# V rows of two late gathers moved between lane groups, and the warming products dropped, in a layer kernel on eight cores

## The chip, the cores and the metric

The kernel runs on 8 cores of one Trainium2 chip, with no exchange between them: each core computes 32 of the 256 output tokens. The metric is the device time of the slowest core in microseconds. Before the change it is 426.52 us (median of 3 runs, 426.01 to 427.46).

## The reference, cut to what matters

One transformer layer. Attention, a short convolution, an output projection and a normalisation make `h`, one row of 2048 numbers per token. The change touches what follows, a product-key retrieval layer (PEER):

```python
q = (xb @ w_query).reshape(PEER_BLOCK, PEER_HEADS, 2, D_HALF)
s = jnp.einsum('thcd,ckd->thck', q, sub_keys)
top_s, top_i = lax.top_k(s, PEER_TOPK)
...
best_s, best_c = lax.top_k(cand, PEER_TOPK)
idx = i1 * N_KEYS + i2                  # 16 experts of 16384 for each token and head
g = jax.nn.softmax(best_s, axis=-1)
u = expert_u[idx]
a = jax.nn.gelu(jnp.einsum('thkd,td->thk', u, xb), approximate=False)
return jnp.einsum('thk,thkd->td', g * a, expert_v[idx])
```

With 8 heads and 16 experts each, a token needs 128 rows of `expert_u` and 128 of `expert_v`, of 2048 float32 numbers each. The layer ends in `layer_norm(DEEPNORM_ALPHA * h + f)`. The input is one sequence of 256 tokens and 16 meta tokens.

## The kernel before

**Lanes and tiles.** A core has 32 tokens x 8 heads = 256 (token, head) pairs. The 128 partitions ("lanes") are 4 heads x 32 tokens; two batches of heads and 16 experts give 32 tiles (`TILES`). In tile g each lane holds one expert. In memory a u row and its v row stand side by side as one row of `peer_uv` (4096 numbers, 16 KiB), so one gather of a tile fetches 128 rows with `indirect_dma_start` from GpSimd, one row to a lane. An index beyond the table is left out by `bounds_check`, and nothing is written to that lane.

**Skipped rows.** Where two lanes of a core have the same expert, the later one (from tile 8, `KEPT`, on) is skipped: its index is pushed out of range by adding 16384, and its partner, the "owner" (tiles 2 to 24, `OWNERS`), does its share with the owner's rows. TensorE spreads the partner lane's h and gate for it (`spread_partners`, L812 to L821), and VectorE forms a second product (`share`, L1371 to L1384).

**Buffers.** Eight pairs of slots (`PAIRS`) in the big ring hold u and v of a tile; tile g takes the pair of tile g - 8, and its gather waits until that tile has been mixed (`wait_pair_free`, on the semaphore `used["v"]`). During the first half of the kernel the same ring streams the weights.

**GpSimd's queue.** The gathers of tiles 0 to 29 in order (L418 to L429), each with u and v together. Then, after `rows_ready` 3, the two last tiles (`LATE`, 30 and 31) in halves and pieces (L431 to L439): u of 30, u of 31, v of 30, the first half of v of 31, then its third and fourth quarters, each by its own index column in `late_rows`.

**VectorE's queue in the second half.** A run of lookups finds the partners and the skipped rows (to L1454); then for each owner tile g: `share(g)`, `weigh(g + 1)`, and joining the partner's weight into `mixing` (L1456). `weigh(g)` (L1366) multiplies the gathered u rows with h and sums them along the row. Tiles 26 to 31 have no share, only `weigh`.

**ScalarE's queue.** For each tile `mix(g)`: GELU of the sums (L1023), then the tile's mixing matrix, 128x32, scaled by it (L1031).

**TensorE's queue.** For each tile `mix_rows(g)` (L823 to L838): 8 products, of 384 columns (L835) and 128 columns (L837), with the mixing matrix as weights and the v rows as data, into one accumulator in PSUM. In the trace each float32 product stands as two instructions, so a tile shows x8 and x8. Ahead of it stands `spread_partners(i + 1)`. After tile 29 there are six products of 256 columns (L875) whose result is not used, the "warming products". Then tile 30, and tile 31 in three steps as its pieces land (L883, L886, L890). Then VectorE's statistics (L1463, L1465) and the normalisation, and two stores.

The order is written out by hand; there is no planner. The functions that the diff touches:

## Time and profile before

| what | value |
|---|---|
| median of 3 runs | 426.52 us |
| the profiled execution's own time | 429.14 us |
| its span (core 2, the slowest) | 427.3 us |
| spans of the eight cores | 420.9 to 427.3 us |
| TensorE matmul, busy | 326.5 us (76%) |
| VectorE, busy | 223.1 us (52%) |
| ScalarE, busy | 70.1 us (16%) |
| GpSimd, busy | 67.7 us (16%) |
| DMA, mean over the span | 322 GB/s, 137.68 MB |

The profile comes from the slowest core of one execution. Busy shares are averages over a weight-streaming half (to some 225 us, when the first gather is issued) and a gathering half, in which different resources are full. Times of instructions are microseconds from the start of the span. A "start" with a DMA named as the releaser is the moment at which the awaited transfer had landed. The page's slices are 10.7 us each.

### The profile page before, as it was taken

The numbers are of one execution on the slowest core, as the hardware profiler recorded it, in microseconds if no ns is written. First come the engines' busy times: TensorE is split into PE (matmuls) and PEld (weight loads), VectorE is DVE, ScalarE is ACT, GpSimd is POOL, SyncE is SP. The second block draws the span as 40 slices with busy tenths as digits, with TensorE's granted clock in tenths as the row PEclk, the third lists the DMA queues.
The fourth block names the chain that finished last, engine by engine and source line by source line (L and its number), as shares of the span: only waits on it lengthen the run. The fifth ranks groups of instructions, "written<-read, shape, count | busy, mean of one in ns | idle before, by whom it ended". The sixth has DMA issues, their size and how long they took to land.

```text
span 427.3 us, 5702 instructions; the slowest of 8 cores (420.9 to 427.3 us)
## 1 busy us (share of the span) xinstructions
PE 326.5 (76%) x2292; PEld 156.9 (37%) x2292; DVE 223.1 (52%) x497; ACT 70.1 (16%) x182; POOL 67.7 (16%) x45
## 2 busy tenths in 40 slices
PE   3999999999978899955767639576857676766545
PEld 1344444344334654222223419443313232322223
DVE  4523000000541401030085397999999999999563
ACT  2531000000412300000030131412111111211111
POOL 1000000000000000000006103124511351635600
PEclk9999999999969857958595767868698777766658
DMA  8999999999999999999999999999999999999950
GB/s 216 325 335 353 332 346 336 340 319 347 340 337 339 340 340 334 325 340 340 341 344 341 342 339 336 337 307 302 328 337 342 341 343 342 340 333 346 336 199 28
DMA packets 16251, 137.68 MB, mean 322 GB/s; under 512 B 2244, under 2 KB 2628, under 8 KB 4435
## 3 DMA queue, kind: packets, MB, share of 16 engines
q1 hardware_dynamic: 10832, 75.77, 52.7%
q0 software_dynamic: 5056, 61.17, 42.1%
q10 hardware_dynamic: 336, 0.37, 0.3%
q8 instruction: 18, 0.29, 0.3%
q14 instruction: 9, 0.07, 0.0%
HBM read 142.99 MB, written 0.26 MB: 335 GB/s over the span
## 4 chain that ended last, share of the span: by engine, by line
PE 48%; DMA 21%; DVE 18%; issue 8%; SPq 3%; ACT 1%; DVEq 0%; ACTq 0%; POOLq 0%
DMA big<-in_w_pq 9%; PE psum L501 7%; PE psum L493 7%; DMA big<-in_peer_uv,rows 6%; DVE big L1382 6%; PE psum L460 4%; DMA big<-in_w_wo 4%; SPq L394 3%; PE psum L820 3%; PE psum L483 3%; PE psum L660 3%; DVE big L1366 2%; PE psum L835 2%; PE psum L544 2%; PE psum L518 2%
## 5 line engine op out<-in xcount | busy, mean ns | idle before, releaser
L415 POOL DMA_INDIRECT big<-in_peer_uv,rows x30 | 49.1, 1637 | 306.1 <-DVE rows L1330 218.6
L1366 DVE SCALAR_TENSOR_TENSOR big<-big,keep,rows_sb 128x2048 f32<-128x2048 f32 x24 | 56.2, 2348 | 8.3 <-DMA big<-in_peer_uv,rows 8.3
L835 PE MATMUL psum<-big,hT 128*32 128x384 f32 x248 | 38.0, 697 | 28.8 <-DVE hT L1456 17.0
L1382 DVE SCALAR_TENSOR_TENSOR big<-big,psum 128x2048 f32<-128x2048 f32 x23 | 52.5, 2284 | 0.2
L820 PE MATMUL psum<-rows_sb,big 32*128 32x512 f32 x184 | 41.0, 820 | 0.0
L727 PE MATMUL psum<-big 128*32 128x256 f32 x256 | 24.6, 529 | 17.4 <-DMA big<-in_w_pq 16.8
L1199 DVE COPY big<-psum 128x512 f32<-128x512 f32 x1 | 0.7, 693 | 70.6 <-PE psum L518 70.6
L501 PE MATMUL psum<-big,hT 128*128 128x512 f32 x64 | 34.9, 626 | 0.0
L493 PE MATMUL psum<-big,hT 128*64 128x512 f32 x128 | 30.6, 623 | 0.0
L817 PE MATMUL psum<-big 32*128 32x128 f32 x46 | 13.9, 391 | 18.0 <-DVE big L1382 17.5
L835 PEld LDWEIGHTS psum<-big,hT 128*32 128x32 f32 x248 | 5.9, 127 | 54.9 <-DVE hT L1456 41.1
L1023 ACT ACTIVATE acted<-dot 128x2 f32<-128x2 f32 (+1 forms) x32 | 6.5, 204 | 87.5 <-DVE big L1382 67.0
L727 PEld LDWEIGHTS psum<-big 128*32 128x32 f32 x256 | 9.0, 139 | 31.1 <-DMA big<-in_w_pq 23.3
L460 PE MATMUL psum<-big 36*128 36x512 f32 (+1 forms) x18 | 15.3, 1044 | 6.5 <-DMA big<-in_rows 6.5
L837 PEld LDWEIGHTS psum<-big,hT 128*32 128x32 f32 x248 | 10.4, 147 | 20.9 <-issue 20.9
L1366 DVE SCALAR_TENSOR_TENSOR big<-big,rows_sb 128x2048 f32<-128x2048 f32 x7 | 16.0, 2286 | 3.6 <-DMA big<-in_peer_uv,rows 3.6
L817 PEld LDWEIGHTS psum<-big 32*128 32x128 f32 x46 | 8.6, 231 | 25.4 <-DVE big L1382 23.9
L503 PEld LDWEIGHTS psum<-big,hT 128*128 128x128 f32 x64 | 12.2, 190 | 15.3 <-issue 15.3
L674 PE MATMUL psum<-big 128*32 128x512 f32 x128 | 15.5, 624 | 2.1 <-DMA big<-in_w_wo 2.1
L837 PE MATMUL psum<-big,hT 128*32 128x128 f32 x248 | 16.1, 342 | 0.0
L763 PE MATMUL psum<-big 128*128 128x128 f32 x60 | 10.9, 344 | 6.3 <-DVE big L1354 6.3
L820 PEld LDWEIGHTS psum<-rows_sb,big 32*128 32x128 f32 x184 | 15.3, 234 | 0.0
(255 smaller groups left out, 437.6 us busy)
## 6 DMA issues: line engine op xcount, KB each, us to landing
big<-in_w_ch SPq DMA_DIRECT2D x16, 1024.0 KB, 22.6
big<-in_w_wo SPq DMA_DIRECT2D x16, 1024.0 KB, 26.5
big<-in_w_pq SPq DMA_DIRECT2D x16, 1024.0 KB, 32.9
big<-in_w_b SPq DMA_DIRECT2D x8, 1024.0 KB, 21.0
big<-in_w_kvq SPq DMA_DIRECT2D x8, 960.0 KB, 20.0
big<-in_w_uq SPq DMA_DIRECT2D x3, 768.0 KB, 16.8
big<-in_x_all SPq DMA_DIRECT2D x2, 1024.0 KB, 9.5
big<-in_w_uk SPq DMA_DIRECT2D x2, 1024.0 KB, 14.8
```

Source lines behind the costliest of these rows:

```text
L415: pool.indirect_dma_start(o, None, source, bass.IndirectOffsetOnAxis(ap=index, axis=0), bounds_check=pieces * N_KEYS * N_KEYS - 1, oob_is_ ...
L460: mm(ps[spread_banks[n]][:, 0:w], row_blocks[:, n * P:(n + 1) * P], row_chunks[:, 0:w], start=True, stop=True).then_inc(rows_spread, 1)
L493: last = mm(ps[which][rows_of(g, 64), :], hT[:, k, 0:64], ch_part(k, which, g), start=k == 0, stop=k == KT - 1)
L501: mm(ps[4 + t][:, :], hT[:, k, t * P:(t + 1) * P], kvq_part(k, 0, KV_RANK), start=k == 0, stop=k == KT - 1)
L674: last = mm(ps[1][rows_of(j), :], stat, slot("wo", n)[:, j * W:(j + 1) * W], start=False, stop=n == KT - 1)
L727: last = mm(ps[batch][rows_of(j), 0:2 * D_HALF], h1T[:, k % J, (k // J) * T:(k // J + 1) * T], w[:, kk, j], start=k == 0, stop=k == KT - 1)
L817: mm(partner_gates, token_rowsT[0:T, i, :], gate_table, start=True, stop=True).then_inc(partner_gate_ready, 1)
L820: last = mm(ps[4 + j][:, :], token_rowsT[rows_of(j), i, :], h1_rows[rows_of(j), j * 512:(j + 1) * 512], start=True, stop=True)
L835: mm(out_most[rows_of(j), :], mixing[:, g, :], v_part(g, j, 0, 3), start=False, stop=False)
L837: last = mm(out_rest[rows_of(j), :], mixing[:, g, :], v_part(g, j, 3, 1), start=False, stop=False)
L1366: nc.vector.scalar_tensor_tensor(out=junk if owner else slot("u", g), in0=slot("u", g), scalar=1.0 if g < KEPT else keep[:, g:g + 1], in1= ...
L1382: nc.vector.scalar_tensor_tensor(out=slot("u", g), in0=slot("u", g), scalar=1.0, in1=partner_h1, op0=ALU.mult, op1=ALU.mult, accum_out=dot ...
```

## The change

Lanes are seen as 16 groups of 8 neighbouring lanes (`LANE_GROUPS`). For each group the number of skipped rows in tiles 8 to 31 is counted, and the groups are ranked by it. The group of rank r has the group of rank 15 - r as its mate. For tile 28 the v rows of a group move to the same places in its mate if the mate skips at least 5 rows more; for tile 29 if it skips at least 13 more (`MOVED`, `MOVED_FROM_LEAD`).

- The count, the ranks and the indices are made by VectorE in four stages after owner tiles 11 to 14 (`balance`), with three sums over the lanes on TensorE in between.
- The gathers of tiles 28 and 29 are taken apart: u, then v without the moved lanes. Two further gathers fetch the moved v rows into buffers of their own (`extra_v`), one ahead of u of tile 30 and one ahead of u of tile 31; the second waits until `weigh(24)` is done, because its buffer is the scratch of the owners' `weigh`.
- ScalarE makes a second mixing matrix for 28 and 29 that is zero in the moved lanes (`stayed_mixing`).
- TensorE turns the weights of the moved lanes to the mate's lanes (`mix_extra`): a product of the 128x128 matrix of moves with the mixing matrix, a copy by ScalarE, and then the same 8 products as for a tile, for each of the two extra buffers. This stands where the warming products stood.

The core of the diff:

```diff
-            for g in range(LATE[0]):
+            for g in range(MOVED[0]):
...
+            pool.wait_ge(balance_made, 4)
+            for n, g in enumerate(MOVED):
+                wait_pair_free(pool, g)
+                gather(slot("u", g), 2, moved_rows[:, n:n + 1], gathered[g % PAIRS])
+                gather(slot("v", g), 2, moved_rows[:, len(MOVED) + n:len(MOVED) + n + 1], moved_v_landed[n])
             pool.wait_ge(rows_ready, 3)
             for i, g in enumerate(LATE):
+                if i < len(MOVED):
+                    if i:
+                        pool.wait_ge(weighed, weighed_tiles(LAST_OWNER))
+                    gather(extra_v[i], 2, moved_rows[:, 2 * len(MOVED) + i:2 * len(MOVED) + i + 1], extra_v_landed)
                 wait_pair_free(pool, g)
-                gather(slot("u", g), 2, late_rows[:, i:i + 1], late_u_landed[i])
+                gather(slot("u", g), 2, late_rows[:, i:i + 1], gathered[g % PAIRS])
...
+            def mix_extra():
+                for n, g in enumerate(MOVED):
+                    pe.wait_ge(mixing_ready, g + 1)
+                    mm(ps[4 + n][:, 0:T], moves[:, n, :], mixing[:, g, :], start=True, stop=True).then_inc(extra_turned, 1)
+                for n in range(len(MOVED)):
+                    pe.wait_ge(extra_ready, n + 1)
+                    pe.wait_ge(extra_v_landed, len(MOVED) * 16)
+                    v = extra_v[n].rearrange("p (q j n) -> p j q n", q=4, j=J)
+                    for j in range(J):
+                        mm(out_most[rows_of(j), :], extra_mixing[:, n, :], v[:, j, 0:3], start=False, stop=False)
+                    for j in range(J):
+                        mm(out_rest[rows_of(j), :], extra_mixing[:, n, :], v[:, j, 3], start=False, stop=False)
...
             for g in range(FIRST_OWNER, LATE[0]):
                 i = g - FIRST_OWNER
+                balance(i - BALANCE_AT)
...
-            for n in range(WARM_MATMULS):
-                mm(ps[2][:, 0:W // 2], ident, h1_alpha[:, 0:W // 2], start=True, stop=True)
+            mix_extra()
             mix_rows(LATE[0])
...
+                if g in MOVED:
+                    act.wait_ge(mixing_ready, g + 1)
+                    act.wait_ge(balance_made, 4)
+                    n = MOVED.index(g)
+                    nc.scalar.activation(stayed_mixing[:, n, :], mixing[:, g, :], ACT.Copy, scale=lane_stays[:, n:n + 1]
+                                         ).then_inc(stayed, 1)
+
+            def copy_extra_mixing(n):
+                act.wait_ge(extra_turned, n + 1)
+                nc.scalar.copy(extra_mixing[:, n, :], ps[4 + n][:, 0:T]).then_inc(extra_ready, 1)
...
+            def balance(stage):
+                if stage == 0:
+                    link(nc.vector.tensor_reduce(lane_skips, skipped[:, KEPT:], AX.X, ALU.add))
+                    ts(group_scaled[:, 0, :], in_group, lane_skips, None, ALU.mult).then_inc(balance_made, 1)
+                elif stage == 1:
+                    dve.wait_ge(balance_summed, 1)
+                    link(stt(out=group_key, in0=ps[3][:, 0:LANE_GROUPS], scalar=float(LANE_GROUPS), in1=slots, ...))
+                    link(stt(out=group_pair[:, 0, :], in0=group_key, ..., accum_out=lane_key))
+                    link(stt(out=group_pair[:, 0, :], in0=group_key, scalar=lane_key, ..., accum_out=lane_rank))
+                    ts(group_scaled[:, 1, :], in_group, lane_rank, float(LANE_GROUPS) / P, ...).then_inc(balance_made, 1)
...
+                elif stage == 2:
+                    dve.wait_ge(balance_summed, 2)
...
+                    for n in range(len(MOVED)):
+                        link(tt(moves[:, n, :].rearrange("p (f l) -> p f l", f=LANE_GROUPS), ...))
...
+                elif stage == 3:
+                    dve.wait_ge(balance_summed, 3)
+                    ts(moved_rows[:, 2 * len(MOVED):3 * len(MOVED)], ps[3][...], off, None, ALU.add).then_inc(balance_made, 1)
...
             for g in OWNERS:
                 share(g)
...
+                balance(g - FIRST_OWNER - BALANCE_AT)
```

The constants get two further tables of 16 and 8 columns, which say in which group a lane is and at which place.

## Rows read from the trace of the kernel before

**Rows 1.** The page's slices of the span: tenths busy of VectorE, GB/s moved.
```profile
DVE  4523000000541401030085397999999999999563
...
GB/s 216 325 335 353 332 346 336 340 319 347 340 337 339 340 340 334 325 340 340 341 344 341 342 339 336 337 307 302 328 337 342 341 343 342 340 333 346 336 199 28
```

**Rows 2.** Cores: span and mean granted clock of TensorE.
```profile
core 2: 427.3 us, clock 0.814
...
core 4: 427.0 us, clock 0.810
```

**Rows 3.** Timeline, VectorE, core 2: start us, duration us, engine, line, operation, [idle before].
```profile
398.51 2.35 DVE L1366 SCALAR_TENSOR_TENSOR big<-big,keep,rows_sb 128x2048 f32<-128x2048 f32 x1 [1.32 <-DMA big<-in_peer_uv,rows]
...
404.57 2.35 DVE L1366 SCALAR_TENSOR_TENSOR big<-big,keep,rows_sb 128x2048 f32<-128x2048 f32 x1 [3.71 <-DMA big<-in_peer_uv,rows]
...
410.25 2.35 DVE L1366 SCALAR_TENSOR_TENSOR big<-big,keep,rows_sb 128x2048 f32<-128x2048 f32 x1 [3.32 <-DMA big<-in_peer_uv,rows]
...
414.80 2.35 DVE L1366 SCALAR_TENSOR_TENSOR big<-big,keep,rows_sb 128x2048 f32<-128x2048 f32 x1
```

**Rows 4.** Windows of the tail, core 2: busy us per engine, PEclk, DMA share, GB/s.
```profile
408.00:411.00 3.00, 1.51 (x16) 0.40 (x8) 0.75 (x1) 0.00 (x0) 0.00 (x0) 0.50 0.72 293
411.00:414.00 3.00, 0.74 (x8) 0.30 (x12) 3.00 (x3) 0.52 (x2) 0.00 (x0) 0.50 0.40 158
414.00:417.00 3.00, 3.00 (x21) 1.82 (x14) 3.00 (x3) 0.52 (x2) 0.00 (x0) 0.50 0.11 45
417.00:420.00 3.00, 3.00 (x13) 2.08 (x15) 0.16 (x2) 1.81 (x3) 0.00 (x0) 0.72 0.02 8
```

**Rows 5.** The page's DMA queues: packets, MB, share of 16 engines.
```profile
q0 software_dynamic: 5056, 61.17, 42.1%
```

**Rows 6.** Timeline of the tail, TensorE, ScalarE and the statistics, core 2.
```profile
413.25 1.51 PE L835 MATMUL psum<-big,hT 128*32 128x384 f32 x8 [3.74 <-ACT hT L1031]
...
415.12 4.61 PE L875 MATMUL psum<-hT,early 128*128 128x256 f32 x12
...
417.43 0.32 ACT L1031 ACTIVATE hT<-hT,acted 128x32 f32<-128x32 f32 x1
...
419.66 0.85 PE L835 MATMUL psum<-big,hT 128*32 128x384 f32 x8
...
420.55 0.61 PE L883 MATMUL psum<-big,hT 128*32 128x256 f32 x8
...
421.45 0.57 DVE L1463 BATCH_NORM_STATS2 own_stats<-psum 128x6 f32<-128x384 f32 x1 [4.29 <-PE psum L886]
```

**Rows 7.** Timeline of the tail, VectorE and TensorE, core 4.
```profile
398.88 2.35 DVE L1366 SCALAR_TENSOR_TENSOR big<-big,keep,rows_sb 128x2048 f32<-128x2048 f32 x1
...
409.69 2.35 DVE L1366 SCALAR_TENSOR_TENSOR big<-big,keep,rows_sb 128x2048 f32<-128x2048 f32 x1 [3.66 <-DMA big<-in_peer_uv,rows]
...
412.69 1.51 PE L835 MATMUL psum<-big,hT 128*32 128x384 f32 x8 [4.08 <-ACT hT L1031]
...
421.11 0.57 DVE L1463 BATCH_NORM_STATS2 own_stats<-psum 128x6 f32<-128x384 f32 x1 [4.51 <-PE psum L886]
```

**Rows 8.** Groups by line and shape, VectorE, core 2, 225 to 428 us: busy us, mean ns.
```profile
L1377 DVE SCALAR_TENSOR_TENSOR own_h<-count,partner_f,psum 128x128 f32<-128x128 f32 x23 | 7.8, 341 | 0.0
...
L1447 DVE TENSOR_SCALAR late_rows<-row_f 128x1 uint32<-128x1 f32 x2 | 0.2, 140 | 0.0
...
L1425 DVE SCALAR_TENSOR_TENSOR row_f<-skipped,row_f 128x24 f32<-128x24 f32 x1 | 0.2, 183 | 0.0
```

**Rows 9.** Timeline, GpSimd's gathers of tiles 28, u31 and the last piece, core 2.
```profile
377.88 2.79 POOL L415 DMA_INDIRECT big<-in_peer_uv,rows  x1 [4.78 <-PE psum L837]
...
392.55 3.06 POOL L415 DMA_INDIRECT big<-in_peer_uv,late_rows  x1 [1.95 <-PE psum L837]
...
402.04 1.01 POOL L415 DMA_INDIRECT big<-in_peer_uv,late_rows  x1 [0.30 <-issue]
```

**Rows 10.** Groups by line and shape, TensorE, core 2, 225 to 428 us.
```profile
L763 PE MATMUL psum<-big 128*128 128x128 f32 x60 | 10.9, 344 | 6.3 <-DVE big L1354 6.3
```

More of the change, by code:

```diff
@@ L69 @@
 MOST_W = W - QUARTER_W
-WARM_MATMULS = 6
+LANE_GROUPS = 16
 class Columns:
@@ L138 @@
 LATE = (TILES - 2, TILES - 1)
+MOVED = (TILES - 4, TILES - 3)
+MOVED_FROM_LEAD = (5, 13)
+BALANCE_AT = 9
 KEPT, FIRST_OWNER, LAST_OWNER = 8, 2, 24
@@ L236, in build @@
         unused, token_rowsT = reuse(expert_mid, (D,), (N_OWNERS, P))
+        token_rows_end = expert_mid[:, D + N_OWNERS * P:]
         gate_table = h1T[0:T, 0, :]
         key_distance, = reuse(own_h, (4, N_KEYS))
+        moves = key_distance
+        stayed_mixing, extra_mixing, group_key, group_pair, group_scaled, lane_score = reuse(
+            hT[:, 3 * W + J * P + TILES * T + N_OWNERS * T:], (len(MOVED), T), (len(MOVED), T), (LANE_GROUPS,), (3, LANE_GROUPS),
+            (2, LANE_GROUPS), (16,))
+        lane_skips, lane_key, lane_rank, lane_mate = (lane_score[:, n:n + 1] for n in range(4))
+        lane_lead, lane_moved, lane_stays, lane_v, lane_shift = (lane_score[:, n:n + len(MOVED)] for n in (4, 6, 8, 10, 12))
+        first_extra, = reuse(token_rows_end, (D,))
+        extra_v = (first_extra, unused)
         h1_rows = rows_sb[:, 0:D]
@@ L822, in spread_partners @@
                 last.then_inc(partner_h1_ready, 1)
+            def balance(stage):
+                if stage == 1:
+                    pe.wait_ge(balance_made, 1)
+                    mm(ps[3][:, 0:LANE_GROUPS], ones[:, :], group_scaled[:, 0, :], start=True, stop=True).then_inc(balance_summed, 1)
+                elif stage == 2:
+                    pe.wait_ge(balance_made, 2)
+                    mm(ps[3][:, LANE_GROUPS:2 * LANE_GROUPS], ones[:, :], group_scaled[:, 1, :], start=True, stop=True
+                       ).then_inc(balance_summed, 1)
+                elif stage == 3:
+                    pe.wait_ge(balance_made, 3)
+                    for n in range(len(MOVED)):
+                        last = mm(ps[3][:, 2 * LANE_GROUPS + n:2 * LANE_GROUPS + n + 1], moves[:, n, :], lane_v[:, n:n + 1],
+                                  start=True, stop=True)
+                    last.then_inc(balance_summed, 1)
+                elif stage == 4:
+                    pe.wait_ge(balance_made, 4)
+            def mix_extra():
[10 more added lines that the diff above has]
+                        mm(out_rest[rows_of(j), :], extra_mixing[:, n, :], v[:, j, 3], start=False, stop=False)
             def mix_rows(g):
-                if g in OWNERS:
+                if g in MOVED:
+                    pe.wait_ge(stayed, MOVED.index(g) + 1)
+                elif g in OWNERS:
                     pe.wait_ge(mixing_joined, OWNERS.index(g) + 1)
@@ L1064, in _ @@
                 mix(g)
+                if g == MOVED[-1]:
+                    for n in range(len(MOVED)):
+                        copy_extra_mixing(n)
             deviation(5, 3)
```

58 lines of the change are left out of this document (50 added, 8 removed).

## The prediction, made before the changed kernel was timed

> **What bounds the kernel now.** I read the page's slices first. Up to about 405 us the core moves 325 to 345 GB/s (two slices near 305), and from slice 26 to 37, some 267 to 395 us, the DVE line stands at 9 [rows 1]: two resources run full beside each other, and which of them ends last must be read at the tail. The table of cores comes second: six cores end at 421.0 to 423.4 us, cores 2 and 4 at 427.3 and 427.0, so those two set the time [rows 2]. Third, VectorE's instructions on core 2. Its products with u (L1366) of tiles 27, 28 and 29 each start at a DMA's landing, at 398.51, 404.57 and 410.25; tile 31's follows without a wait [rows 3]. So from tile 27 on the transfers lead and VectorE has slack.  Fourth, the windows of the tail. They fall from 293 GB/s to 158, 45 and 8 [rows 4]: the transfers don't end together. Between 408 and 420 us 504 GB/s x 3 us = 1.51 MB moved, which 16 equal engines would have moved in 4.4 us, by 412.4; the last bytes came after 417. Some DMA engines hold more work than others.
>
> I can say why. A gather's 128 rows go to 16 lane groups of 8. I evaluated the reference's routing for its drawn inputs and applied the kernel's rule (a pair of equal experts in one core, the later one skipped). Core 2 skips 363 rows; 4096-363 = 3733 rows of 16 KiB are 61.16 MB, and the page has 61.17 [rows 5]. By group the 363 lie unevenly, 14 to 33 of 256. If each group is one DMA engine that works in order, the busiest must end tile 27 after 213 rows, tile 28 after 220, tile 29 after 228. The landings in rows 3 are 6.06 and 5.68 us apart, together 11.74 us for 15 rows: 0.78 us a row, and 340/16 GB/s gives 0.77. The busiest has 242 rows in all, the mean 233.3.
>
> Last, TensorE behind it, on core 2 [rows 6]: tile 29 mixed from 413.25 (3.0 us after its product with u started), six warming products 415.12 to 419.73, tile 30 at 419.66, tile 31's parts at 420.55, statistics at 421.45, end 5.9 us later. The warming outlasts the tile 31 weights, ready at 417.75 (417.43 + 0.32). From the start of mixing tile 29 to the statistics it is 8.2 us; core 4 has 8.42 (412.69 to 421.11), in the same order [rows 7].
>
> **The change part by part.**
> *VectorE, added.* Twenty operations: 1 ahead of the owners' loop, 2, 8, 8 and 1 after tiles 11, 12, 13 and 14. Two are 128x128 (0.34 by the nearest row), eight work on 16 or 24 columns (0.18, and about 0.08 for the five that accumulate or pass through a wait), ten on one or two columns (0.14) [rows 8]: 0.68+1.44+0.4+1.4 = 3.9, with the waits between linked ones 4.0 us. Bounds: 20 x 0.14 = 2.8 and 20 x 0.26 = 5.2. There VectorE has no gap, so all of it delays tiles 12 to 26. What hides it is the later wait for landings. On core 2 tile 27 started at 398.51; without waits tile 29 would start 2 x 2.27 later less the 1.32 that tile 27 waited: 401.7. With 4.0 added that is 405.7. On core 4 tile 27 started at 398.88 unhindered, so tile 29 could start at 403.4; with 4.0 added 407.4, and before it started at 409.69 [rows 7]. There 2.3 us are the most that any earlier landing can give.
> *Issue.* Gathers from tile 20 on are issued 4 us later, since they wait for a tile 8 earlier to be mixed. The queue hides it: tile 28 was issued at 377.88 and landed at 404.57 [rows 9]. The lightest engine has 33-14 = 19 rows, 15 us, less ahead of it than the busiest, so 26.7-15 = 12 us of queue, of which the delay takes 4. POOL has four more gathers, two split ones and two extra ones, at 1 to 3 us each. The last issue, 402.04 before, becomes about 409 at worst; its rows need to be there only by 416. I cost both at nothing. Bounds: 0, and 2 us if light engines run dry, which then fall on engines that have 4 rows to spare.
> *Order.* u of 28 and 29 now comes apart from v. Tile 29's product no longer waits for its own v, half a tile: 8 half rows x 8 KiB at 21.25 GB/s = 3.1 us, less skips. And if its group moves v of tile 28, that half is not in front either. In rows, busiest engine of core 2: 222 instead of 228, so u29 lands 4.6 us earlier, at 405.7; core 4: 221 instead of 228, 404.3. v29 (226 rows, by a group with too small a lead to move) lands on core 2 at 408.7; u31 at 231 instead of 235. The last piece comes at 237 instead of 242 rows, at about 415. The bytes are the same.
> *ScalarE.* Tiles 28 and 29 get one more scaling of 128x32, 0.32 [rows 6]: with its semaphore +0.4 us before mixing.
> *TensorE.* The small products of the four balance stages stand in its queue ahead of work that waits for VectorE anyway: nothing, at most 0.3 each. The warming goes (-4.6 us of occupation). In its place: two turns (0.34 each by the 128x128 row [rows 10]), a copy of 0.3 and semaphores, 0.85 us before the first extra product can start; then 8 products for each extra buffer (x16 in the trace), like two tiles' mixing, 1.87 each at half clock (413.25 to 415.12). So mixing tile 30 starts 1.87+0.85+3.74 = 6.5 us after tile 29's, against 6.4 before. Useful work takes the place of idle work and the chain keeps its length. If the clock is up by then, 8.3 us from tile 29's start to the statistics; if not, tiles 30 and 31 take twice as long, 9.9. I take 8.3 on core 2 and its own 8.4 on core 4, as the rows nearest to it.
> *A rule weighed.* The granted clock was 0.50 from 408 to 417 and rose inside the warming products [rows 4]. The Trainium skill (TensorE: Matmul & The Clock Gate, "Part 1: The HAM clock gate") says that the throttled state is the default and that activity releases it. By it, dropping the warming and putting a pause of 0.85 in its place may leave the tail cold; by the row, any products in that place do. By the rule the sum loses 1.6 us, rival 2 below, which stands without it.
>
> **Sum.** Core 2: u29 at 405.7 and VectorE at 405.7 agree; weights ready 405.7+3.0+0.4 = 409.1, v29 there at 408.7; statistics 409.1+8.3 = 417.4 instead of 421.45; end 423.3. Core 4: VectorE 407.4, mixing at 407.4+3.4 = 410.8 instead of 412.69; statistics 419.2 instead of 421.11; end 425.1. The others end earlier. The slowest core goes from 427.3 to 425.1, -2.2 us. The profiled execution took 429.14 (1.84 around its span) and becomes 426.9; the median of the runs, 426.52, lies 2.6 under the profiled one, and by the same difference becomes **424.3 us**. Its own range is 423.4 to 425.3.
>
> **Rivals.**
> 1. *VectorE's additions cost less than half, or core 4's lateness is this execution's only.* For it: core 2's schedule is bound by landings and by VectorE at once, core 4 alone by VectorE. Then core 2 decides, 427.3 to 423.3, -4.0: 422.5. Against it: core 4's tile 27 started with no wait at all.
> 2. *The tail of TensorE runs at half clock.* Core 4: 410.8+9.9 = 420.7, and 0.2 for the statistics' product; statistics 420.9 instead of 421.11, end 426.8, -0.5 on the slowest: 426.0. For it: the pause and the clock of 0.50. Against it: the extra products follow after under a microsecond and are more of them (32 against 12 in the rows' count).
> 3. *The laggard is not the group that the skips name, or too few leads reach 5 and 13.* Then nothing is balanced, but the split alone brings u29 3 us forward (core 4: 406.7, under VectorE's 407.4), and core 2's tile 29 mixes at 410.9 since v29 still comes at 410.3: statistics 419.1. 424.4, the forecast's time by another way. The last bytes would still come at 418.
> 4. *The extra gathers arrive late: slower.* TensorE's queue holds the extra products ahead of tiles 30 and 31, and they wait for both extra gathers. The second waits for tile 24's product with u and is issued around 396 on core 2, just ahead of u31. u31 was issued at 392.55 and its product started at 414.80, 22 us later [rows 3, 9]. If the extra one also takes 22 us, it lands at 418.3, and the statistics come 3.74+0.89+0.9 later, 423.8 instead of 421.45: +2.4, 428.9. It decides from a landing after 415.9. Against it: few of its lanes hold rows, and by rows it lands before 411.
>
> **How the numbers follow.** Forecast 0.52, rival 3 (same time) 0.08, rival 1 0.16, rival 2 0.14, rival 4 0.07, the rest unnamed 0.03. Faster or slower by 0.3% (1.3 us, about what a measurement can tell) means under 425.2 or over 427.8. Faster: nearly all of the forecast, rivals 3 and 1: 0.71. Same: rival 2 and the forecast's upper edge: 0.2. Slower: 0.09. The range holds forecast and rival 1 and reaches to rival 2: 421.8 to 426.4.
>
> **What would show it.** Tiles 12 to 15 on VectorE should take 4 us more together. Tile 29's product with u should start near 405.7 on core 2 and 407.4 on core 4, the latter with no wait for a landing. The fall of the transfers should be steeper: over 200 GB/s for three more us, nothing after 416. The extra products should start within a microsecond of tile 29's end. The prediction is wrong if the landing of u29 moves by under 2 us, if VectorE's additions exceed 5.5 us, or if the extra products wait for a gather.

## The result, and the profile of the changed kernel

The changed kernel takes 424.89 us in the median against 427.44 for the kernel before, 26 runs each. The ratio is 0.9952 with a 95% interval of 0.9935 to 0.9969, so 0.48% or 2.05 us less. The forecast was 0.52%. In some runs the cores of one die have a lower clock and take longer; the ratios and the mean spans below leave these out, the medians do not. A finer measure is used below as well: the mean of the eight core spans over the runs of a kernel. Its standard errors are 0.09 to 0.3 us, so it separates more than the slowest core does. It fell by 1.6 to 1.7 us, against the runs of the kernel before that stand beside the experiments on two other occasions.

The number fits, but a good part of the way to it does not. That is seen from the table of cores of the changed kernel, which answers to [rows 2]:

```profile
core 0: 419.7 us, clock 0.818
core 1: 423.9 us, clock 0.832
core 2: 420.4 us, clock 0.816
core 3: 422.5 us, clock 0.820
core 4: 418.4 us, clock 0.813
core 5: 422.8 us, clock 0.824
core 6: 422.2 us, clock 0.818
core 7: 420.1 us, clock 0.828
```

Cores 2 and 4, the slowest before by 3.6 us or more, are now among the quickest. Core 1 is last. The slices of the page of the changed kernel (core 1) answer to [rows 1]:

```profile
DVE  4534000000371310121058478999999999999974
...
GB/s 211 326 338 345 338 345 335 340 332 337 342 330 339 339 322 344 335 349 343 344 337 301 322 346 336 340 324 302 328 334 343 335 353 339 348 339 339 339 342 56
```

The last two slices hold 342 and 56 GB/s where 199 and 28 stood. The windows of core 1's tail show the same more closely (busy us of TensorE, its weight loads, VectorE, ScalarE and GpSimd, then clock, DMA share and GB/s), and answer to [rows 4]:

```profile
405.00:408.00 3.00, 1.34 (x28) 0.42 (x16) 2.73 (x4) 1.05 (x4) 1.32 (x1) 1.00 0.98 320
408.00:411.00 3.00, 2.22 (x28) 1.23 (x32) 0.99 (x1) 1.01 (x4) 0.00 (x0) 1.00 1.01 386
411.00:414.00 3.00, 1.35 (x28) 0.61 (x20) 3.00 (x3) 0.52 (x2) 0.00 (x0) 1.00 0.75 303
414.00:417.00 3.00, 2.22 (x24) 1.37 (x28) 0.64 (x2) 1.81 (x3) 0.00 (x0) 0.64 0.15 61
417.00:420.00 3.00, 1.81 (x26) 1.07 (x17) 1.41 (x5) 0.06 (x1) 0.00 (x0) 0.79 0.00 0
```

From 408 on 386, 303, 61 and 0 GB/s, against 293, 158, 45 and 8 on core 2 before: on this core the transfers fall more steeply, and nothing moves after 417. These are two different cores, though. On core 2 of the changed kernel the same four windows have 107, 19, 0 and 87 GB/s (the last are the stores). The clock was 1.00 up to 414 and fell to 0.64 in the window in which TensorE had waited since 412.35.

What ended last is in the timeline of core 1's tail, TensorE (start us, duration us, engine, line, operation, count, idle before), the answer to [rows 6]:

```profile
408.73 0.85 PE L901 MATMUL psum<-big,hT 128*32 128x384 f32 x8 [1.20 <-ACT hT L1103]
409.40 0.40 PE L903 MATMUL psum<-big,hT 128*32 128x128 f32 x8
409.73 0.63 PE L875 MATMUL psum<-hT,own_h 128*128 128x32 f32 x4
410.41 0.85 PE L881 MATMUL psum<-big,hT 128*32 128x384 f32 x8
...
411.95 0.40 PE L883 MATMUL psum<-big,hT 128*32 128x128 f32 x8
414.78 1.48 PE L901 MATMUL psum<-big,hT 128*32 128x384 f32 x8 [2.43 <-DMA big<-in_peer_uv,late_rows]
...
416.38 1.16 PE L949 MATMUL psum<-big,hT 128*32 128x256 f32 x8
...
417.66 0.73 PE L956 MATMUL psum<-big,hT 128*32 128x128 f32 x8
```

Tile 29 is mixed at 408.73 and the turns (L875) follow. The extra products (L881) start 0.6 us after tile 29's last product and are done at 412.35. Then tile 30 waits 2.43 us for its v rows, which land at 414.78, and its products take 1.48 us, since the clock had fallen.

VectorE on the same core shows who waits for a landing there, the answer to [rows 3]:

```profile
405.38 2.35 DVE L1442 SCALAR_TENSOR_TENSOR big<-big,keep,rows_sb 128x2048 f32<-128x2048 f32 x1
...
410.01 2.35 DVE L1442 SCALAR_TENSOR_TENSOR big<-big,keep,rows_sb 128x2048 f32<-128x2048 f32 x1 [2.28 <-DMA big<-in_peer_uv,late_rows]
412.29 2.35 DVE L1442 SCALAR_TENSOR_TENSOR big<-big,keep,rows_sb 128x2048 f32<-128x2048 f32 x1
...
418.00 0.57 DVE L1585 BATCH_NORM_STATS2 own_stats<-psum 128x6 f32<-128x384 f32 x1 [3.36 <-PE psum L952]
```

Tile 29's product (405.38) no longer waits, tile 30's waits 2.28 us, tile 31's follows it, and the statistics start at 418.00.

**Where the slowest core comes from.** There are two sources. The first belongs to a single execution. VectorE's first product with a partner's row (L1382 before, L1458 after) is the first step of the owners' loop. On core 4 of the kernel before it starts here, and ahead of it stands a copy of tile scores that waited for TensorE:

```profile
247.47 0.42 DVE L1296 COPY hT<-psum 128x256 f32<-128x256 f32 x1 [5.34 <-PE psum L743]
...
283.10 2.29 DVE L1382 SCALAR_TENSOR_TENSOR big<-big,psum 128x2048 f32<-128x2048 f32 x1
```

The same two on core 4 of the changed kernel:

```profile
239.69 0.42 DVE L1375 COPY hT<-psum 128x256 f32<-128x256 f32 x1
...
275.30 2.29 DVE L1458 SCALAR_TENSOR_TENSOR big<-big,psum 128x2048 f32<-128x2048 f32 x1
```

Core 4 came to the loop 7.8 us earlier, all of it already there at the copy, before anything that the change touches. Over 90 executions of the kernel before (those of the experiments' sets that the ratios use) core 4 is the slowest in 6 only, and lies 0.3 us under the mean of the eight. Over the eight cores, the start of that product and the span of the core:

| core | 0 | 1 | 2 | 3 | 4 | 5 | 6 | 7 |
|---|---|---|---|---|---|---|---|---|
| before: loop starts | 279.4 | 277.9 | 281.0 | 275.0 | 283.1 | 276.9 | 277.0 | 275.8 |
| before: span | 422.4 | 422.5 | 427.3 | 421.0 | 427.0 | 423.4 | 420.9 | 421.5 |
| after: loop starts | 274.6 | 281.7 | 276.9 | 278.1 | 275.3 | 279.8 | 279.8 | 277.0 |
| after: span | 419.7 | 423.9 | 420.4 | 422.5 | 418.4 | 422.8 | 422.2 | 420.1 |

The correlation is 0.88 before and 0.93 after; in the profiled executions of the experiments it lies between 0.25 and 0.93.

The second source lasts. By core, the span less the mean of the eight, over those 90 executions of the kernel before and over 37 of the changed kernel (standard errors 0.15 to 0.3):

| core | 0 | 1 | 2 | 3 | 4 | 5 | 6 | 7 |
|---|---|---|---|---|---|---|---|---|
| before, us | -1.1 | -0.6 | +2.0 | -0.1 | -0.3 | +1.1 | -0.3 | -0.7 |
| after, us | +0.5 | +0.3 | -0.7 | +0.9 | -0.2 | +0.6 | -0.9 | -0.5 |

Core 2 is the slowest in 41 of the 90, and in 3 of the 37. It does not come to the loop late as a rule (0.4 us after the mean over 13 profiled executions, standard error 0.5), so most of this lateness seems to arise behind the loop's start. The change takes it away: core 2's span falls by 4.2 to 4.4 us in the mean, the others' by 0.2 to 2.7. Of core 2's 4.1 us above the mean in the profile before, about half was lasting, and core 4's 3.8 was that execution's.

### The profile page after: what moved, and what is told of

It is laid out like the page before. It is cut to its first block, busy times and chain, and to the rows that moved or that the text cites. A ratio compares the mean times of both kernels' runs of the same rounds, so it can differ in the third digit from the quotient of the medians.

```text
span 423.9 us, 5806 instructions; the slowest of 8 cores (418.4 to 423.9 us)
## 1 busy us (share of the span) xinstructions
PE 325.0 (77%) x2324; PEld 155.2 (37%) x2324; DVE 225.9 (53%) x521; ACT 71.1 (17%) x186; POOL 71.0 (17%) x49
## 3 DMA queue, kind: packets, MB, share of 16 engines
q0 software_dynamic: 5632, 61.63, 42.9%
## 4 chain that ended last, share of the span: by engine, by line
PE 43%; DVE 21%; DMA 19%; issue 11%; SPq 4%; ACT 1%; POOL 1%; DVEq 0%; ACTq 0%; POOLq 0%
DMA big<-in_w_pq 9%; PE psum L522 7%; PE psum L530 7%; DVE big L1458 7%; DMA big<-in_peer_uv,late_rows 4%; DMA big<-in_w_wo 4%; PE psum L489 4%; SPq L414 4%; PE psum L512 3%; PE psum L689 3%; PE psum L849 3%; DVE big L1442 2%; PE psum L547 2%; PE psum L573 2%; DMA big<-in_rows 2%
## 5 line engine op out<-in xcount | busy, mean ns | idle before, releaser
L435 POOL DMA_INDIRECT big<-in_peer_uv,rows x28 | 43.8, 1564 | 304.5 <-DVE rows L1409 220.7
L1458 DVE SCALAR_TENSOR_TENSOR big<-big,psum 128x2048 f32<-128x2048 f32 x23 | 52.5, 2284 | 0.2
L849 PE MATMUL psum<-rows_sb,big 32*128 32x512 f32 x184 | 42.0, 838 | 0.0
L522 PE MATMUL psum<-big,hT 128*64 128x512 f32 x128 | 31.5, 638 | 0.0
L703 PE MATMUL psum<-big 128*32 128x512 f32 x128 | 16.4, 651 | 3.0 <-DMA big<-in_w_wo 3.0
L792 PE MATMUL psum<-big 128*128 128x128 f32 x60 | 9.9, 320 | 6.9 <-DVE big L1433 6.9
```

The costliest lines, as they stand in the source:

```text
L435: pool.indirect_dma_start(o, None, source, bass.IndirectOffsetOnAxis(ap=index, axis=0), bounds_check=pieces * N_KEYS * N_KEYS - 1, oob_is_ ...
L522: last = mm(ps[which][rows_of(g, 64), :], hT[:, k, 0:64], ch_part(k, which, g), start=k == 0, stop=k == KT - 1)
L849: last = mm(ps[4 + j][:, :], token_rowsT[rows_of(j), i, :], h1_rows[rows_of(j), j * 512:(j + 1) * 512], start=True, stop=True)
L1458: nc.vector.scalar_tensor_tensor(out=slot("u", g), in0=slot("u", g), scalar=1.0, in1=partner_h1, op0=ALU.mult, op1=ALU.mult, accum_out=dot ...
```

## The experiments

Twelve runs in three sets of four (1 to 4, 5 to 8, 9 to 12), each set on a chip of its own with its own runs of the kernel before; the last set's chip was slower by 1%. Ratios are to those runs, so kernels of different sets are compared through them. "Mean span" is the measure named above, less that of the kernel before in the same set.

| kernel | ratio, 95% interval | mean span, us |
|---|---|---|
| 1 no warming | 0.9989 [0.9956, 1.0023] | -0.1 |
| 2 changed kernel, nothing moved | 0.9972 [0.9941, 1.0004] | -1.0 |
| 3 split only, no warming | 1.0001 [0.9970, 1.0031] | +0.1 |
| 4 changed kernel and 3 warming products | 0.9966 [0.9921, 1.0011] | -0.9 |
| 5 18 more operations on VectorE | 0.9947 [0.9920, 0.9975] | -1.8 |
| 6 split only, warming kept | 0.9952 [0.9922, 0.9983] | -1.1 |
| 7 without the v gathers of tiles 30, 31 | 0.9908 [0.9880, 0.9936] | -2.8 |
| 8 v of tile 30 first | 0.9980 [0.9951, 1.0009] | -0.1 |
| 9 changed kernel, last set | 0.9975 [0.9949, 1.0000] | -1.6 |
| 10 as 2, last set | 0.9967 [0.9943, 0.9990] | -1.0 |
| 11 changed kernel and 1 warming product | 0.9968 [0.9939, 0.9996] | -1.6 |
| 12 as 6, last set | 0.9967 [0.9949, 0.9985] | -1.2 |

The second table is from the one profiled execution of some of them: mean over the eight cores of the start of the owners' loop, of tile 29's product with u, of mixing tile 30 and of the statistics, and the distance of the last two. The cores' mean clock was 0.80 in experiment 1's execution and 0.82 to 0.83 in the others.

| kernel | loop starts | u29's product | tile 30 mixed | statistics | distance |
|---|---|---|---|---|---|
| before | 278.3 | 406.3 | 415.5 | 417.3 | 1.8 |
| 1 no warming | 278.9 | 407.4 | 414.6 | 417.8 | 3.2 |
| 3 split, no warming | 277.3 | 403.1 | 413.3 | 416.6 | 3.3 |
| 6 split, warming | 277.3 | 402.2 | 412.7 | 414.9 | 2.2 |
| changed | 277.9 | 402.6 | 412.7 | 415.3 | 2.5 |

**Experiment 1: no warming.** The kernel before without its warming products.

```diff
-            for n in range(WARM_MATMULS):
-                mm(ps[2][:, 0:W // 2], ident, h1_alpha[:, 0:W // 2], start=True, stop=True)
```

> The kernel before, without its six warming products and with nothing in their place. Theory A (the warming outlasts the weights of tile 31 on the slow cores, so it is itself a cost): on core 2 of the profile before, the weights are ready at 417.75; tile 30 mixed by then at half clock and tile 31 at half clock in about 1.5 us give statistics at 419.3 instead of 421.45, -2.1 us; on the cores with statistics at 415 to 417 it gives 0.5 to 1. The slowest core: -1 to -2 us, ratio 0.995 to 0.998. Theory B (the warming pays for itself, the clock at the end is worth what it costs): 0 to +1 us, ratio 1.000 to 1.002.

No gain, and 0.1 us in the mean span. The timeline of its core 2, TensorE, shows both halves:

```profile
416.72 1.51 PE L835 MATMUL psum<-big,hT 128*32 128x384 f32 x8 [3.07 <-ACT hT L1029]
...
419.74 1.51 PE L835 MATMUL psum<-big,hT 128*32 128x384 f32 x8 [1.08 <-DMA big<-in_peer_uv,late_rows]
...
421.41 1.11 PE L881 MATMUL psum<-big,hT 128*32 128x256 f32 x8
```

Tile 29 is mixed at 416.72 and TensorE is free at 418.65. Tile 30 then waits for its own v rows until 419.74. All eight cores of this execution wait for that landing; before, the warming covered it. And once tile 30 is being mixed the statistics follow 3.2 us later instead of 1.8 (second table), as products that took 0.85 now take 1.51. What the removed queueing gave (tile 30 is mixed 0.9 us earlier), the half clock took back.

**Experiment 2: the changed kernel with no row moved.** The extra products and gathers stay, with all rows skipped in them.

```diff
-MOVED_FROM_LEAD = (5, 13)
+MOVED_FROM_LEAD = (99, 99)
```

> The changed kernel with both leads set to 99: every step of the change is made, but no group moves a row, and both extra gathers fetch nothing. Theory A (the forecast's rival 3: the split of u and v gives the gain, VectorE and TensorE set the end): the same time as the changed kernel, within 0.5 us, ratio to the kernel before 0.994 to 0.997. Theory B (the last transfers set the end since the change: in its profile tile 30 waits for its v until 414.78 on the slowest core): the busiest engine has 4 to 7 rows of 0.77 us more, so 3 to 4 us slower than the changed kernel, ratio 1.002 to 1.005.

It keeps 1.0 of the 1.7 us of mean span: most of the gain without balancing. On core 2 it keeps less, 1.9 of 4.4.

**Experiment 3: the split alone.** The kernel before, u and v of tiles 28 and 29 gathered apart, no warming, no counting and no extra products.

```diff
-            for g in range(LATE[0]):
+            for g in range(SPLIT[0]):
...
+            for n, g in enumerate(SPLIT):
+                wait_pair_free(pool, g)
+                gather(slot("u", g), 2, split_rows[:, n:n + 1], gathered[g % PAIRS])
+                gather(slot("v", g), 2, split_rows[:, len(SPLIT) + n:len(SPLIT) + n + 1], split_v_landed[n])
...
-            for n in range(WARM_MATMULS):
-                mm(ps[2][:, 0:W // 2], ident, h1_alpha[:, 0:W // 2], start=True, stop=True)
```

> The kernel before without the warming products and with u and v of tiles 28 and 29 gathered apart, in the changed kernel's order; no counting on VectorE beyond two small index operations, no extra gathers, no extra products. Theory A (the split is the gain): at least as fast as the changed kernel, ratio 0.990 to 0.995. Theory B (the last transfers are the bound): like the first run of this set, without warming, within 0.5 us, because the last bytes come no earlier.

Nothing at all in the time, though u29's product starts 3.2 us earlier and tile 30 is mixed 2.2 us earlier than before. Core 1, TensorE:

```profile
406.65 1.51 PE L844 MATMUL psum<-big,hT 128*32 128x384 f32 x8 [4.64 <-DMA big<-in_peer_uv,split_rows]
...
415.19 1.51 PE L844 MATMUL psum<-big,hT 128*32 128x384 f32 x8 [6.60 <-DMA big<-in_peer_uv,late_rows]
```

TensorE stands still for 6.6 us and runs all that is left at 0.50 of the clock. All eight cores wait for v30 again, and counted from the loop's start it comes no earlier than in experiment 1: 136.0 us behind it here, 135.6 there, 135.4 in experiment 6. The split brings tile 29 forward, and not the last rows. That is this run's theory B.

**Experiment 4: three warming products behind the extra ones.**

```diff
+            for n in range(3):
+                mm(ps[2][:, 0:W // 2], ident, h1_alpha[:, 0:W // 2], start=True, stop=True)
```

> The changed kernel with three warming products of 256 columns between the extra products and tile 30. In the changed kernel's profile TensorE stands idle there for 0 to 3.5 us on most cores, and the slowest core then mixes tiles 30 and 31 at half clock (1.6 us for tile 30, 1.6 for the parts of tile 31, where other cores need 0.9 and 0.9). Theory A (the idle time before tile 30 lets the clock fall, and this costs up to 1.6 us at the end): 0.5 to 1.5 us faster than the changed kernel, ratio 0.992 to 0.994. Theory B (the products delay tile 30 on cores that have no idle time there, 1.1 to 2.3 us, and the slowest core changes): same or up to 1 us slower, ratio 0.995 to 0.998.

0.7 to 0.8 us worse than the changed kernel's runs in the other sets. On core 1 the extra products ran late and at half clock, and the three stand in front of tile 30 and hold it. Core 1, TensorE:

```profile
409.67 1.51 PE L881 MATMUL psum<-big,hT 128*32 128x384 f32 x8 [2.40 <-DMA big<-in_peer_uv,moved_rows]
...
413.25 1.57 PE L943 MATMUL psum<-hT,early 128*128 128x256 f32 x6
414.74 0.85 PE L901 MATMUL psum<-big,hT 128*32 128x384 f32 x8
```

**Experiment 5: 18 more operations on VectorE**, of 128x2, ahead of the partner's product of tile 17.

```diff
+                if g == 16:
+                    for _ in range(18):
+                        link(ts(spare[:, :], row_f[:, MOVED[0]:LATE[0]], 2.0, None, ALU.mult))
```

> The changed kernel with 18 more small linked operations on VectorE after tile 16 (about 3.6 us, as much as the change's own additions cost there), whose result is not used. Theory A (forecast: on the slowest core VectorE's schedule sets tile 29, so its time counts): 2 to 3.6 us slower than the changed kernel, ratio to the kernel before 1.000 to 1.004. Theory B (the transfers set the end and VectorE catches up in tiles 26 to 29): 0 to 1 us slower than the changed kernel, ratio 0.995 to 0.998.

It costs nothing: ratio 0.9947, and the mean span is no higher than the changed kernel's. Core 2, VectorE, has the dose and what became of it (the added group, then tiles 29 to 31 with no wait for a landing):

```profile
354.28 3.81 DVE L1583 TENSOR_SCALAR spare<-row_f 128x2 f32<-128x2 f32 x18
...
404.54 2.34 DVE L1443 SCALAR_TENSOR_TENSOR big<-big,keep,rows_sb 128x2048 f32<-128x2048 f32 x1
...
406.81 2.34 DVE L1443 SCALAR_TENSOR_TENSOR big<-big,keep,rows_sb 128x2048 f32<-128x2048 f32 x1
...
409.09 2.34 DVE L1443 SCALAR_TENSOR_TENSOR big<-big,keep,rows_sb 128x2048 f32<-128x2048 f32 x1
```

The 3.8 us push VectorE into the waits that tiles 28 to 31 had: over the eight cores of the profiled execution tile 28's product starts 4.1 us later than in the changed kernel, tile 31's 0.5. Mixing tile 30 starts 0.7 us later. Three of the eight cores still wait for v30 there, on the other five VectorE's delay has used the wait up. So the 3.7 us that the change itself adds probably cost nothing either.

**Experiment 6: the split, with the warming kept.** Experiment 3 with the two warming lines left in.

> The kernel before with u and v of tiles 28 and 29 gathered apart, and with its six warming products kept: the run without them (split only) with the warming put back. Theory A (split and a running clock together are worth the 1.0 us by which the changed kernel without moved rows was faster than the kernel before; the extra products there act as warming): mean span of the cores 421.8 to 422.4 where the kernel before has 423.0, ratio 0.996 to 0.998. Theory B (that 1.0 us came from something else, or is chance): within 0.3 us of the kernel before, ratio 0.999 to 1.001.

Ratio 0.9952, the changed kernel's own, and 1.1 us of mean span (1.2 in experiment 12), with none of the counting, moving and extra products. Core 1, TensorE:

```profile
406.06 3.52 PE L884 MATMUL psum<-hT,early 128*128 128x256 f32 x12
412.88 0.85 PE L844 MATMUL psum<-big,hT 128*32 128x384 f32 x8 [3.31 <-DMA big<-in_peer_uv,late_rows]
...
414.26 0.72 PE L895 MATMUL psum<-big,hT 128*32 128x128 f32 x8
```

The warming ends at 409.58 and tile 30 still runs at 0.85 after a wait of 3.31 us. Against experiment 3, which differs by the warming alone but ran on another chip, that is 1.2 us of mean span, each less its own runs of the kernel before; and the distance from tile 30 to the statistics is 1.1 us shorter in the second table. The Trainium skill (TensorE: Matmul & The Clock Gate, "Part 1: The HAM clock gate") says that the throttled state is the default and that activity releases it; the pair of experiments 3 and 6 agrees.

**Experiment 7: the tail without v30 and v31.**

```diff
-            gather(slot("v", LATE[0]), 2, late_rows[:, 2:3], next_to_last_v_landed)
-            gather(slot("v", LATE[1])[:, 0:D // 2], 4, late_rows[:, 3:4], last_v_landed[0])
-            for h in range(2):
-                lo = (2 + h) * D // 4
-                gather(slot("v", LATE[1])[:, lo:lo + D // 4], 8, late_rows[:, 4 + h:5 + h], last_v_landed[1 + h])
...
-                    pe.wait_ge(next_to_last_v_landed, 16)
+                    pass
...
-            pe.wait_ge(last_v_landed[0], 16)
...
-            pe.wait_ge(last_v_landed[1], 16)
...
-            pe.wait_ge(last_v_landed[2], 16)
```

> The changed kernel without the gathers of v of tiles 30 and 31 (the products read what older tiles left in those slots, so the output lacks these two tiles' rows). It shows what the end is once the last 2 MB are not waited for. Theory A (the last v rows are the gate of the tail now): the end moves forward to what comes next, u31's landing, its product 2.35 us, weights 0.65, tile 31; 2 to 3.5 us faster than the changed kernel, ratio 0.987 to 0.991. Theory B (TensorE's chain after tile 29 is the gate, as forecast): under 0.7 us faster, ratio 0.994 or more.

It takes 1.1 to 1.3 us more off the mean span. Core 0, TensorE:

```profile
410.23 0.83 PE L896 MATMUL psum<-big,hT 128*32 128x384 f32 x8
...
412.45 0.64 PE L943 MATMUL psum<-big,hT 128*32 128x256 f32 x8 [1.17 <-ACT hT L1089]
```

Tile 30 follows the extra products at once, and then tile 31 waits for its weights, behind VectorE's last product. So the next bound is little more than a microsecond away: the landing of the last v rows can't be worth more than that by itself.

**Experiment 8: v of tile 30 first.** It is gathered ahead of u31, and mixed between the turns and the extra products.

```diff
+                if i == 0:
+                    gather(slot("v", LATE[0]), 2, late_rows[:, 2:3], next_to_last_v_landed)
...
-            gather(slot("v", LATE[0]), 2, late_rows[:, 2:3], next_to_last_v_landed)
...
+                mix_rows(LATE[0])
```

> The changed kernel with v of tile 30 gathered right behind u of tile 30, ahead of the second extra gather and of u of tile 31, and with tile 30 mixed ahead of the extra products on TensorE. The same bytes and products in another order. In the changed kernel tile 30 waits on most cores for its v (414.78 on the slowest) and two tiles must be mixed after it; here only tile 31 is left, whose u comes half a tile later (3.1 us). Theory A (the mixing of tile 30 behind its late v is 0.9 to 1.7 us of pure tail): 0.5 to 1.5 us faster than the changed kernel, ratio 0.991 to 0.994, mean span of the cores 419.8 to 420.8. Theory B (u of tile 31 becomes the gate: landing at about 413, product 2.35, weights 0.65, tile 31 at 416 as before): same as the changed kernel within 0.4 us, ratio 0.995 to 0.996.

1.4 us worse in the mean span than the changed kernel. Core 7, VectorE:

```profile
409.80 2.35 DVE L1443 SCALAR_TENSOR_TENSOR big<-big,keep,rows_sb 128x2048 f32<-128x2048 f32 x1 [2.73 <-DMA big<-in_peer_uv,late_rows]
...
415.48 2.35 DVE L1443 SCALAR_TENSOR_TENSOR big<-big,keep,rows_sb 128x2048 f32<-128x2048 f32 x1 [3.32 <-DMA big<-in_peer_uv,late_rows]
```

u31, now behind v30 in the queue, starts its product 5.7 us after u30's; on core 1 of the changed kernel it was 2.3 (over the eight cores 5.0 against 2.6). The wait has moved, and is no shorter.

**Experiments 9 to 12: the last set.** The changed kernel and experiments 2 and 6 once more, and the changed kernel with one warming product behind the extra ones, side by side.

```diff
+            mm(ps[2][:, 0:W // 2], ident, h1_alpha[:, 0:W // 2], start=True, stop=True)
```

> The changed kernel again, unaltered, on one chip with the three runs below, because what they are to tell apart is under 1 us. All theories: ratio 0.993 to 0.997, mean span of the cores 1.2 to 2.0 us under the kernel before.

> The changed kernel with both leads at 99 (no row moved), again, beside the changed kernel on one chip. Counted from the routing, moving takes the busiest lane group from 7.9 rows over the mean to 2.9 (mean of the cores), 5 rows or up to 3.9 us of its engine. Theory A (the last transfers were the only gate): 2.5 to 3.9 us slower than the changed kernel. Theory B (the run without the last v rows showed the next gate 1.3 us behind, and without moving the products of tiles 30 and 31 overlap the lag): mean span 0.4 to 1.2 us longer than the changed kernel, ratio to the kernel before 0.996 to 0.999.

> The changed kernel with one warming product (0.5 us) between the extra products and tile 30, where three made it no faster. Theory A (a clock kept up at the end is worth more than 0.5 us of delay on the cores that don't wait there): 0.2 to 0.8 us faster than the changed kernel. Theory B: within 0.3 us of it.

> The kernel before with only the split of u and v of tiles 28 and 29, warming products kept, again, beside the changed kernel on one chip. Theory A (split and clock give 1 us, the moving gives the rest): mean span 0.4 to 1.0 us longer than the changed kernel, as with no row moved. Theory B (moving is worth nothing, all of the gain is the split with a running clock): within 0.3 us of the changed kernel.

At the slowest core the four are alike: 0.9967 to 0.9975, all intervals overlapping. In the mean span the changed kernel is 0.57 us (standard error 0.23) below the same without moves, and 0.34 (0.24) below the split with warming. One warming product changes nothing (0.06). So the moving of rows is worth half a microsecond of mean span, and at the slowest core nothing that these runs can tell. It is not spread evenly: on core 2 the changed kernel is 1.9 us (0.7) below the same without moves and 1.4 (0.7) below the split, on core 0 it is 1.7 (0.8) and 3.2 (0.8) above them.

## Why the prediction was right in its time, and where its steps were not

The time, its sign and its range held. The step that the change was built on did not.

- **"16 lane groups of 8", each one DMA engine: does not fit.** The prediction took eight neighbouring lanes for one engine's share, and the change moves rows between such groups. The traces do not say which engine moved a row, but the routing gives each lane's rows, and the eight cores are eight tests. The count below repeats the prediction's (363 skipped on core 2, 14 to 33 by group) and sets it beside a second layout, in which an engine serves two groups of four lanes 32 apart: lanes 0 to 3 with 32 to 35, 4 to 7 with 36 to 39, and so on in each half of the 128. "Missing at the end" is measured: how many us of transfer, at the core's own rate from 380 to 398 us, are missing in the 16 us before its last gathered packet ends. It is the mean of six profiles without moved rows (before, 1, 3, 6, 10, 12), and of four with them (changed, 4, 9, 11).

| core | 0 | 1 | 2 | 3 | 4 | 5 | 6 | 7 |
|---|---|---|---|---|---|---|---|---|
| without moves: most rows of a group over the mean, neighbours | 8.0 | 9.9 | 8.7 | 8.2 | 8.0 | 4.7 | 6.8 | 9.1 |
| the same, four and four | 7.0 | 5.9 | 10.7 | 9.2 | 8.0 | 11.7 | 6.8 | 7.1 |
| missing at the end, us | 3.5 | 4.1 | 6.0 | 4.6 | 4.9 | 6.6 | 4.2 | 3.9 |
| with moves: neighbours | 3.5 | 3.4 | 3.7 | 2.2 | 2.0 | 1.7 | 2.3 | 3.1 |
| the same, four and four | 6.5 | 4.9 | 6.7 | 7.7 | 7.5 | 9.7 | 5.3 | 5.6 |
| missing at the end, us | 4.7 | 4.0 | 4.2 | 5.1 | 4.1 | 4.9 | 4.3 | 3.7 |

  Without moves, what is missing follows the layout of four and four (correlation 0.92) and not that of neighbours (-0.58); the lasting lateness of the cores before does the same (0.86 and -0.32). Of 20000 layouts drawn at random, 16 groups of 8 lanes each, one in a thousand reaches 0.92. By neighbours the moves take the busiest group from 7.9 rows over the mean to 2.7, 5 rows or 4 us at 0.77 us a row. By four and four they take it from 8.3 to 6.7 only, about 1.2 us by the same price, and most of it on core 2 (4.0 rows) and core 5 (2.0). That is where they helped: with them core 2 misses 1.8 us less and core 5 1.7 less, the other six 0.1 more in the mean. So the moves were aimed at groups that, by all that fits, are not the engines, and what they gave came by luck. The second layout was found by comparing, not tested by a kernel that moves rows by it.

The other steps, one by one:

- **VectorE's additions, 4.0 us: the size held.** The partner products on core 1 of the changed kernel, VectorE:

```profile
321.15 2.29 DVE L1458 SCALAR_TENSOR_TENSOR big<-big,psum 128x2048 f32<-128x2048 f32 x1
...
326.06 2.28 DVE L1458 SCALAR_TENSOR_TENSOR big<-big,psum 128x2048 f32<-128x2048 f32 x1
...
331.63 2.28 DVE L1458 SCALAR_TENSOR_TENSOR big<-big,psum 128x2048 f32<-128x2048 f32 x1
...
337.77 2.28 DVE L1458 SCALAR_TENSOR_TENSOR big<-big,psum 128x2048 f32<-128x2048 f32 x1
...
344.39 2.28 DVE L1458 SCALAR_TENSOR_TENSOR big<-big,psum 128x2048 f32<-128x2048 f32 x1
...
349.40 2.29 DVE L1458 SCALAR_TENSOR_TENSOR big<-big,psum 128x2048 f32<-128x2048 f32 x1
```

  The first period is 4.91 us, the next four 5.57, 6.14, 6.62 and 5.01: 3.7 us more together.
- **"VectorE sets core 4", product at 407.4 with no wait: failed.** It started at 401.11 and had waited 1.74 us for the landing. The step took core 4's lateness [rows 7] for a trait of the core. It was there at 247 us of that one execution, and gone in the next. Rival 1 had named this and had the chance 0.16. Its price for core 2, -4.0 us, is what core 2 lost in the mean (4.2 to 4.4), but then other cores end last, so the slowest of eight falls by less. Experiment 5 agrees that VectorE does not set the time: another 3.8 us on it cost nothing that is seen.
- **Issue at nothing, last one by 409: held.** The last gather of core 1 is issued at 404.32. The queue carries 5632 packets against 5056 [rows 5], 144 for each of four more gathers, with the bytes of each core unchanged (61.17 MB on core 2 in both).
- **Order, u29 earlier: direction held, cause half.** On core 2 the product started at 403.59 (forecast 405.7), 6.7 us earlier than before, of which 4.1 us are that core's earlier loop. Over eight cores it is 3.7 us earlier, but the split alone has 3.2 to 4.1. The part put down to moved rows does not show here.
- **The extra products within 1 us of tile 29: held where the gather was there.** On core 1 they started 0.6 us after its last product (409.40 + 0.40, then 410.41). On four of the eight cores (0, 3, 6 and 7, by 0.73 to 2.56 us) they waited for an extra gather, as rival 4 had it, and the prediction had named this as a sign of being wrong. It cost nothing that is seen, for all four then waited for v30 as well (core 0: until 411.70), so its price of +2.4 us did not come.
- **The warming as 4.6 us of occupation ahead of tile 30: failed.** It stood on TensorE's queue, and v30's landing stood right behind it. Experiment 1 removes the first and finds the second. The warming had next to no price, and it had a worth: with it gone and nothing in its place the tail runs at half clock.
- **"The chain keeps its length", 8.3 us: mis-sized on the slowest core.** On core 1 it was 9.3 us (408.73 to 418.00): the extra products were done early and at full clock, then 2.43 us of waiting for v30 and products of 1.48 us again. On core 2, where nothing waited, it was 7.6 us.
- **Rival 2, tail at half clock, 1.6 us: partly real.** Seen whole in experiments 1 and 3 (3.2 and 3.3 us from tile 30 to the statistics, against 1.8), in part in the changed kernel (2.5), and there most on core 3 (3.3) and on its slowest, core 1 (3.2, 414.78 to 418.00).
- **Rival 3, the laggard is another group and the split alone gives the forecast's time (chance 0.08): nearest to what came, with one condition.** Without any filling the split gives nothing (experiment 3); with the clock kept up, by the old warming or by the new products, it gives 1.0 to 1.2 us of the 1.7 (experiments 2, 6, 10, 12). Its sign, last bytes as late as before, came too: counted from the start of the core's loop, the last gathered packet ends 136.9 us later before and 136.5 after, and 137.8 without moves against 138.3 with them in the last set.
- **The transfers' steeper end: held on core 1 of that one execution only,** with over 200 GB/s for three more us (303 from 411 to 414) and a last 61 GB/s from 414 to 417, where the end was forecast at 416. Core by core the end is steeper on cores 2 and 5 (table above).
- **A reading:** the page's slices up to 405 us run from 319 to 353 GB/s beside the two near 305, not from 325 to 345, and the six quicker cores from 420.9 us, not 421.0. Nothing rests on either.

So the forecast of -2.2 us came out as -2.05 by other terms, and that the two are so close is luck. Splitting u and v takes tile 29 and the filling products out of the way before v30 lands, the filling keeps the clock up for what follows, and both are needed: the filling without the split is the kernel before, the split without filling gives nothing, and together they give 1.0 to 1.2 us of mean span. The moved rows add some 0.6. Three things stay open. Whether moving rows between groups of four and four would give the 4 us that the prediction counted on. What the moving is worth at the slowest core, where the spread of the cores hides it. And what makes one core late at 240 us in one execution and not in the next.

## What to carry to other kernels

Before a slowest core's timeline is read as what bounds the kernel, look at when that core entered the stage, and compare it with its neighbours: the two cores that ended 5 us behind the other six here had entered it 4.0 and 6.1 us behind them. Then count over many executions which core is the slowest: here one of the two was late by chance, and the other in nearly half of all. Where a change rests on a layout that no row shows, such as which lanes share a DMA engine, test the layout over all cores before building on it. Before an instruction that fills a wait is removed, look at what else lands in its shadow, as it may cover another wait and may keep the clock up. Split a change into its order, its filling and its balancing, and run each alone: here the order and the filling gave most, and only together.

## What the runs showed of the hardware

- The same products with tile 30 and 31, from the start of mixing to the statistics, took 1.8 us at a granted clock near 1 and 3.3 us at 0.50. On core 1 the granted clock was 1.00 from 408 to 414 in experiment 6 and 0.50 from 408 to 417 in experiment 3.
- Four more gathers made 5632 packets out of 5056, 144 each, and the count is the same in experiment 2, where two of them fetch nothing. The rate in front of the tail did not fall: 335 to 353 GB/s in slices 31 to 38, against 333 to 346.
- Which lanes share a DMA engine in these gathers: two groups of four lanes, 32 apart, fit what is missing at the end of the transfers over eight cores (correlation 0.92), eight neighbouring lanes do not (-0.58). This is inferred, not seen.
- Cores of one execution come to the same stage up to 8 us apart (275.0 to 283.1), in another order in the next, and their spans follow, with a correlation of 0.88 and 0.93 in this pair and 0.25 to 0.93 in the experiments. Beside it stands a lasting part: core 2 of the kernel before lies 2.0 us above the mean over 90 executions.
